# Keys and values of four token blocks moved to the head of an eight-core encoder block

## The edit

The eight KV tiles are sent twice. The first copy (KV0) now leads the program: with each tile PE forms the keys and values of the core's own two blocks and of chunks 0 and 1 (24 matmuls on a tile instead of 12 of QG). QG, AB and the second copy follow, the latter for chunks 2 to 13 only. The rotation, the weighting and the states of these four blocks move with them. The columns of x^T come two at a time, the first half of tile 0 is the first transfer, the own rows follow tile 4, both Sines come earlier, and PE's warm-up is 14 matmuls instead of 20. On VectorE the first 18 taps now stand ahead of the rotation of chunk 2, the first chunk of the loop. The number of matmuls of the projections is the same.

```diff
-QG, AB, KV, XK, WO, XV_A, XQ, XV_B, XO, MLP = 0, 8, 16, 24, 32, 40, 44, 52, 56, 64
-N_TILES = 128
+KV0, QG, AB, KV, XK, WO, XV_A, XQ, XV_B, XO, MLP = 0, 8, 16, 24, 32, 40, 48, 52, 60, 64, 72
+N_TILES = 136
...
-        CONV_TAPS_UNTIL = 6
+        CONV_TAPS_UNTIL = 7
...
+            sp.dma_start(wraw[:, 0, 0:512], d["tiles"][0][:, 0:512]).then_inc(w_first, 16)
             sp.dma_start(first[:, :], d["first"]).then_inc(xth_in[0], 16)
-            sp.dma_start(wraw[:, 0, 0:512], d["tiles"][0][:, 0:512]).then_inc(w_first, 16)
+            sp.dma_start(two_raw[:, 0, :], d["xt_two"][:, 0, :]).then_inc(two_first, 16)
             sp.dma_start(wraw[:, 0, 512:1024], d["tiles"][0][:, 512:1024]).then_inc(w_full[0], 16)
...
+            load_columns(1, 1)
+            load_tile(KV0 + 1)
+            sp.dma_start(table[:, :], d["table"]).then_inc(cols_in, 16)
+            load_columns(2, 2)
...
             pe.wait_ge(consts, 4)
-            for _ in range(20):
+            for _ in range(14):
                 pe.matmul(ps[:, 0, 0:P], ones[:, :], ones[:, :], start=True, stop=True)
...
+            def opening_keys_values():
...
+                for c in range(2):
+                    pe.wait_ge(w_hi, c + 1)
+                    product(0, 2, c, high, whi)
+                    product(0, 3, c, high, whi)
+                    pe.wait_ge(xth_l, 1)
+                    product(0, 2, c, low, whi)
+                    product(0, 3, c, low, whi)
+                    pe.wait_ge(two_l, 1)
+                    for n in range(2):
+                        product(0, n, c, high, whi)
+                        product(0, n, c, low, whi)
...
+                pe.wait_ge(w_hi, HI_COUNT[KV0 + KT])
+                lo_ready(KV0 + KT - 1)
+                pe.wait_ge(xth_l, KT)
+                pe.wait_ge(two_l, KT)
+                for n in range(4):
+                    for k in range(KT - 2, KT):
+                        for x in (high, low):
+                            for c in range(2):
+                                product(k, n, c, x, whi)
+                        for c in range(2):
+                            ins = product(k, n, c, high, wlo, k == KT - 1)
...
+            opening_keys_values()
+            pe.wait_ge(rope_t, 6)
+            pe.wait_ge(v_ev, 2)
+            for k in range(KT):
+                tokens_by_columns(QG + k, [k], (4, 6, 5, 7), own_hi, own_lo, 2, k == 0, k == KT - 1)
...
+                    if p == 0 and j == 2:
+                        chunk_state(0)
+                        chunk_state(1)
                         turn_rms()
...
-            own_keys_values()
-            turn_queries_keys(0, 1)
-            for r in range(RC):
+            for r in range(2, RC):
                 keys_values(r + 2)
-                if r == 0:
-                    turn_queries_keys(2, 3)
-                if r:
+                if r == 2:
+                    turn_queries_keys(0, 1, 2, 3)
+                if r >= 3:
                     chunk_state(r - 1)
-                if r == 1:
+                if r == 3:
                     own_scores(0, 1)
...
-            for r in range(RC):
-                if r < 2:
-                    pool.wait_ge(qk_mm, 4)
-                else:
-                    pool.wait_ge(kvp_mm, r - 1)
+            for r in range(2, RC):
+                pool.wait_ge(kvp_mm, r - 1)
                 rope_add(4 + r, k_rot[r % 2])
-                if r == 0:
+                if r == 2:
                     pool.wait_ge(q_copy, 2)
...
+            for r in range(2):
+                if r == 1:
+                    chunk_weights(1)
+                dve.wait_ge(kv_mm, r + 1)
+                rope(r, ps[:, 4 + 2 * r, :], cos_t[:, r, :], sin_t[:, r, :])
+                weighted_values(r, 5 + 2 * r)
...
             for t in range(TT):
-                rope(t, q_rot[:, t, :], own_cs[:, 0, t, :], own_cs[:, 1, t, :])
...
+                rope(4 + t, q_rot[:, t, :], own_cs[:, 0, t, :], own_cs[:, 1, t, :])
+                split_low(30 + t)
+            split_low(32, 33)
...
-            turned_qk_low(0, 1)
-            taps_done = 0
+            def more_taps(start, count):
+                end = min(CT * TAPS, start + count)
+                for n in range(start, end):
+                    tap(n)
+                return end
+
+            taps_done = more_taps(0, 18)
             dve.wait_ge(dm_exp, 1)
-            dve.wait_ge(wx_exp, 1)
-            for r in range(RC):
+            for r in range(2, RC):
```

More of the change, by code:

```diff
@@ L327, in _ @@
             sp.dma_start(edge_rows, d["x_edge"]).then_inc(edge_in, 16)
-            for i in range(AB + 2, KV + 2):
+            load_tile(KV0 + 5)
+            load_rows(0)
+            load_columns(6, 2)
+            load_tile(KV0 + 6)
+            load_tile(KV0 + 7)
+            load_rows(1)
+            for i in range(QG, QG + 4):
                 load_tile(i)
[L330 to L333, removed]
+            for i in range(QG + 4, KV + 2):
                 load_tile(i)
-            load_chunk(1)
-            load_tile(XK)
-            load_tile(XK + 1)
-            for r in range(RC):
-                if r >= 2:
+            load_chunk(2)
+            load_chunk(3)
+            load_rows(2)
+            for i in range(KV + 2, XK + 2):
+                load_tile(i)
+            for r in range(2, RC):
+                if r >= 4:
                     load_chunk(r)
-                if r:
+                if r >= 3:
                     load_rows(r)
@@ L396, in rope_add @@
                 pool.tensor_tensor(dst, rt[0], rt[1], ALU.add).then_inc(rope_out, 1)
+            for r in range(2):
+                rope_add(r, k_rot[r])
             for t in range(TT):
[L399 to L404, removed]
+                rope_add(2 + t, k_own[:, t, :])
+            chunk_low(2)
+            chunk_low(3)
+            for t in range(TT):
+                rope_add(4 + t, q_rot[:, t, :])
             def sum_channels(src, n):
@@ L532, in _, with high, low, product @@
[L532 to L539, removed]
+            def opening_keys_values():
+                banks = ((4, 5), (6, 7), (0, 1), (2, 3))
+                def high(k, n):
+                    return two_hi[:, k, P * n:P * (n + 1)] if n < 2 else own_hi(k, n - 2)
+                def low(k, n):
+                    return two_lo[:, k, P * n:P * (n + 1)] if n < 2 else own_lo(k, n - 2)
+                def product(k, n, c, x, w, last=False):
+                    return mm(ps[:, banks[n][c], :], x(k, n), w[:, (KV0 + k) % SLOTS, 512 * c:512 * c + 512],
+                              start=(k == 0 and x is high and w is whi), stop=last)
+                for c in range(2):
[10 more added lines that the diff above has]
+                for c in range(2):
+                    pe.wait_ge(w_lo, c + 1)
+                    for n in range(4):
+                        ins = product(0, n, c, high, wlo)
+                ins.then_inc(w_used, 1)
+                for k in range(1, KT - 2):
+                    pe.wait_ge(w_hi, HI_COUNT[KV0 + k + 1])
+                    for n in (2, 3, 0, 1):
+                        if n == 2:
+                            pe.wait_ge(xth_l, k + 1)
+                        if n == 0:
+                            pe.wait_ge(two_l, k + 1)
+                        for x in (high, low):
+                            for c in range(2):
+                                product(k, n, c, x, whi)
+                    lo_ready(KV0 + k)
+                    for n in range(4):
+                        for c in range(2):
+                            ins = product(k, n, c, high, wlo)
+                    ins.then_inc(w_used, 1)
+                pe.wait_ge(w_hi, HI_COUNT[KV0 + KT])
+                lo_ready(KV0 + KT - 1)
+                pe.wait_ge(xth_l, KT)
+                pe.wait_ge(two_l, KT)
+                for n in range(4):
+                    for k in range(KT - 2, KT):
+                        for x in (high, low):
+                            for c in range(2):
+                                product(k, n, c, x, whi)
+                        for c in range(2):
+                            ins = product(k, n, c, high, wlo, k == KT - 1)
+                        if n == 3:
+                            ins.then_inc(w_used, 1)
+                        elif k == KT - 1:
+                            ins.then_inc(kv_mm, 1)
@@ L551, in turn_rms, with chunk_state @@
                 ins.then_inc(row_mm, 1)
+            def chunk_state(r):
+                bank = STATE_BANK[r % 2 if r < 2 else 2 + r % 2]
+                if r < 2:
+                    pe.wait_ge(rope_out, r + 1)
+                    pe.wait_ge(v_ev, r + 1)
+                    pe.wait_ge(q_ev, TT)
+                    pe.wait_ge(g_ev, 1)
+                else:
+                    pe.wait_ge(rope_out, r + 5)
+                    pe.wait_ge(v_ev, r + 3)
+                    if r < 4:
+                        pe.wait_ge(qk_lo, 4)
+                    else:
```

(111 more changed lines are left out.)

307 lines of the change are left out of this document (130 added, 177 removed).

## The program it belongs to

```python
def reference(x, mem, positions, ...):          # x (1, 2048, 1024), mem (1, 256, 1024), float32
    h = rmsnorm(x, mix_norm_w)
    proj = h @ w_in                              # 1024 -> q, k, v, gate (512 each), a, b (512 each)
    y_ret = retention_group(p_q, p_k, p_v, p_g, positions, decay_f, decay_b, gn_w, gn_b)   # 4 heads, both directions, rotary q and k
    y_conv = conformer_conv_group(p_a, p_b, conv_w, conv_b, ln_w, ln_b)                    # gate, 31-tap depthwise convolution, layernorm
    x = x + concatenate([y_ret, y_conv]) @ w_out
    x = x + memory_cross_attention(rmsnorm(x), rmsnorm(mem), w_xq, w_xkv, w_xo)
    x = x + square(relu(rmsnorm(x) @ w_ff1)) @ w_ff2
    return rmsnorm(x)
```

## Baseline

| what | value |
|---|---|
| time before, undisturbed runs | 582.77 and 582.9 us |
| the profiled execution | 582.93 us, span of the slowest core 581.1 us |
| cores, shortest to longest span | 579.9 to 581.1 us |
| busy: PE, DVE, ACT, POOL | 573.1, 410.3, 268.0, 222.2 us |
| chain of waits, by engine | PE 96%, DMA 1%, DVE 1%, ACT 1% |
| PE's waits, all | 1.1 us at the start (constants), 0.3, 0.2, 0.2 and 0.2 us |
| granted clock of PE, all stretches up to 560 us | 1.00 |
| first matmul of the projection begins | 8.16 us |
| DMA from 10 to 40 us | all engines busy, 312 to 350 GB/s |
| DMA from 60 to 120 us | share 0.15 to 0.21 |
| DVE `TENSOR_SCALAR` of 128x1024 float32 (L1281, at 17.36 us) | 0.69 us |
| GpSimd's waits for a rotation between chunks (L396) | 6 to 9 us each at 94 to 125 us |

### Profiler output for the unedited kernel

One profiled execution on the slowest core, in us unless ns is written; L12 is line 12 of the kernel. 1 busy time (PEld: TensorE's weight loads), 2 busy tenths in 40 slices (PEclk: granted clock), 3 DMA queues, 4 the chain that ended last, 5 costly groups with the idle time before them and its releaser, 6 DMA issues.

```text
span 581.1 us, 8237 instructions; the slowest of 8 cores (579.9 to 581.1 us)
## 1 busy us (share of the span) xinstructions
PE 573.1 (99%) x3316; PEld 501.0 (86%) x3316; DVE 410.3 (71%) x619; ACT 268.0 (46%) x414; POOL 222.2 (38%) x121
## 2 busy tenths in 40 slices
PE   9999999999999999999999999999999999999995
PEld 8799888888888888899988998889998988988974
DVE  3979848999999523655963777546786595695673
ACT  4798644111122212645352865445647156165253
POOL 3400055422224433239581033200753462471553
PEclk9999999999999999999999999999999999999999
DMA  7998302222332253487295544446566565656502
GB/s 227 330 324 276 104 1 72 73 73 73 107 110 73 74 145 94 141 219 236 89 274 181 177 150 120 136 144 186 183 188 188 188 186 184 188 186 190 163 1 73
DMA packets 25717, 89.03 MB, mean 153 GB/s; under 512 B 2864, under 2 KB 4144, under 8 KB 25552
## 3 DMA queue, kind: packets, MB, share of 16 engines
q1 hardware_dynamic: 25536, 88.32, 49.8%
q10 hardware_dynamic: 144, 0.20, 0.1%
HBM read 87.46 MB, written 1.05 MB: 152 GB/s over the span
## 4 chain that ended last, share of the span: by engine, by line
PE 96%; DMA 1%; DVE 1%; ACT 1%; SPq 0%; issue 0%; DVEq 0%
PE ps L607 18%; PE ps L478 18%; PE ps L485 9%; PE ps L609 9%; PE ps L891 5%; PE ps L892 5%; PE ps L898 5%; PE ps L498 4%; PE ps L504 4%; PE ps L499 4%; PE ps L576 3%; PE ps L626 2%; PE ps L927 2%; DMA wraw<-in_tiles 1%; PE ps L580 1%; PE ps L864 1%
## 5 line engine op out<-in xcount | busy, mean ns | idle before, releaser
L442 POOL TENSOR_TENSOR wraw_r<-wraw,whi 128x1024 fp32r<-128x1024 f32 x48 | 127.3, 2671 | 162.7 <-ACT whi L953 162.7
L607 PE MATMUL ps<-whi,chunk_reg_r 128*128 128x512 f32 x448 | 123.8, 398 | 0.0
L607 PEld LDWEIGHTS ps<-whi,chunk_reg_r 128*128 128x128 f32 x448 | 83.1, 188 | 19.5
L1231 DVE SCALAR_TENSOR_TENSOR wraw_r<-wraw,table,whi 128x512 fp32r<-128x512 f32 x80 | 91.9, 1216 | 4.8 <-ACT whi L953 4.7
L609 PE MATMUL ps<-wraw_r,chunk_reg_r 128*128 128x512 f32 x224 | 70.4, 395 | 0.0
L953 ACT ACTIVATE whi<-wraw 128x1024 fp32r<-128x1024 f32 x64 | 65.3, 1056 | 7.6 <-DMA wraw<-in_tiles 7.5
L1013 ACT ACTIVATE chunk_reg_r<-chunk_reg 128x1024 fp32r<-128x1024 f32 x14 | 14.8, 1060 | 106.7 <-DMA chunk_reg<-in_xt_rest 106.7
L891 PE MATMUL ps<-rope_reg_r,whi 128*128 128x256 f32 x256 | 62.1, 281 | 0.2 <-DVE rope_reg_r L1524 0.2
L892 PE MATMUL ps<-rope_reg_r,whi 128*128 128x256 f32 x256 | 62.0, 281 | 0.0
L396 POOL TENSOR_TENSOR rope_reg<-rope_reg 128x512 f32<-128x512 f32 x16 | 20.8, 1298 | 99.1 <-DVE rope_reg L1357 99.1
L478 PE MATMUL ps<-whi,chunk_reg_r 128*128 128x512 f32 x224 | 56.8, 395 | 0.0
(11 more groups left out here) (275 smaller groups left out, 1138.2 us busy)
## 6 DMA issues: line engine op xcount, KB each, us to landing
wraw<-in_tiles SPq DMA_DIRECT2D x127, 512.0 KB, 4.7
chunk_reg<-in_xt_rest SPq DMA_DIRECT2D x14, 512.0 KB, 5.0
rope_reg<-in_x_rest SPq DMA_DIRECT2D x14, 512.0 KB, 5.9
res<-in_x_own SPq DMA_DIRECT2D x2, 512.0 KB, 14.1
own_reg<-in_mem_t SPq DMA_DIRECT2D x1, 1024.0 KB, 8.9
rope_reg<-in_mem SPq DMA_DIRECT2D x2, 512.0 KB, 4.3
own_reg<-in_xt_halo SPq DMA_DIRECT2D x7, 144.0 KB, 8.9
wraw<-in_tiles SPq DMA_DIRECT2D x2, 256.0 KB, 4.4
```

Source lines behind the costliest of these rows:

```text
L442: pool.tensor_tensor(wlo[:, s, :], wraw[:, s, :], whi[:, s, :], ALU.subtract).then_inc(w_lo_pool, 1)
L607: mm(ps[:, pair + c, :], x, whi[:, s, 512 * c:512 * c + 512], start=(k == 0 and opening), stop=False)
L1231: dve.scalar_tensor_tensor(out=wlo[:, s, cut], in0=wraw[:, s, cut], scalar=norm_col(c), in1=whi[:, s, cut], op0=ALU.mult, op1=ALU.subtract ...
```

## Measured

Run time went up by 1.7%.

The kernel after takes 593.17 us (median) against 583.2 us of before: ratio 1.0173, interval 1.0162 to 1.0184. The profiled execution took 593.19 us; its slowest core spans 591.4 us, 10.3 us more than the 581.1 of before, and the other cores span 588.2 to 591.3 us.

A forecast was written before the change was run, and what follows sets the result against it. TensorE was taken to bound the kernel, almost without waits. The sum was 582.9 - 2.4 (opening) + 0.9 (wait at the loop's entry) = 581.4 us, put at 581.1 with room for a smaller wait; range 579.6 to 584.5 us.

The forecast's parts named there:

- 2.4 us won in the opening: Opening: shorter warm-up and 24 matmuls a tile bring the work that stood at 17.73 us to 15.3.
- 0.9 us given back at the entry of the chunk loop: Before chunk 4: new TensorE waiting of about 0.9 us, behind VectorE's rotation and GpSimd's work.
- the doubled tiles cost transfers and splits that have room: Opening: sending and splitting the KV tiles twice fits in spare time; no loss was put down for it.
- no wait after it: Opening: tile 0 done at 12.5 us, after which TensorE waits for no tile.
- the rotation ends about 19 us after the loop begins: Chunk loop, VectorE: chunk 2's rotation, behind 18 taps, ends about 19 us after the loop begins.
- 27.7 us against 26.8, a wait of 0.9 us: Loop entry: GpSimd's sum (1.3), query scaling (4.95) and low parts (2.44) end at 27.7 us; TensorE needs them at 26.8.
- The disputed term: VectorE ahead of chunk 2's rotation: first four taps cost about 1 us, not 7.64, as GpSimd should be idle.
- The warm-up: Start of TensorE: 28 warm-up instructions instead of 40, ending at about 6.4 us instead of about 8.2.
- 0.5 us of waiting: Opening: TensorE waits half a microsecond for tile 0's second half, with tile 0 done at 12.5 us.
- The other side: Before chunk 4: if four taps again cost 7.6 us, rotation slips 6.6 us, TensorE stands still, about 588 us.

## Review

### Why the prediction was wrong

The prediction said 581.1 us, 2.4 us won in the opening and 0.9 us given back at the entry of the chunk loop. The kernel took 593.2 us. **The main cause: the new order puts VectorE on TensorE's path, where it had room before.** It does so in two places.

- **Tiles 6 and 7, 6.0 us on the slowest core: the step "the doubled tiles cost transfers and splits that have room" and "no wait after it" failed.** The keys and values of four blocks now ask for tile 7 at 43 us, and there VectorE still had the four decay masks (4.67 us) ahead of the low part of tile 7. TensorE stood still for 3.17 us, and its clock fell to half for the next matmuls, which cost 2.8 us more. On all eight cores it went on 0.10 us after VectorE's second low part. With the masks moved behind chunk 1 alone the kernel took 590.4 us, and this wait and the half clock behind it were gone on every core; the rest of the 6.0 us didn't come back, since waits for transfers and for other splits took its place. With ScalarE's Sines moved instead it took 595.4 us, no gain.
- **The chunk loop, 5.2 us on the slowest core, the wait before chunk 4 being 3.3 of them and the half clock behind it 1.6.** The step that failed is the term "the rotation ends about 19 us after the loop begins" in the sum "27.7 us against 26.8, a wait of 0.9 us": it ended 21.0 us after, so the chain ended 29.8 us after, and TensorE needed it at about 26.6. The disputed term in it was nearly right: the first four taps, which had taken 7.6 us and were put at about 1, took 1.38. But VectorE came to them late, 12.1 us after the loop's first matmul. Two operations ahead of them were longer than elsewhere in the same run, by 2.0 us together: a pair of subtractions took 3.46 us, where one takes 1.24 in the median, and GpSimd's rotation sum, which VectorE waited for, 2.27 instead of 1.30. A slow clock after a wait wasn't in the sum either.
- **Behind that wait stands a lack of time up to chunk 7, where the taps have to end.** The taps need a and b, which now come behind the keys and values of four blocks: they begin at 123.1 us, before at 96.4, with 12 chunks left beside them instead of 14. An iteration of VectorE with 18 taps takes 12.7 us (rotations at 160.32 and 173.04), a chunk on TensorE 12.1 us (groups at 168.10 and 180.19), so VectorE can't catch up while it has taps. Before, its iterations took as long (rotations at 122.87 and 135.62), and TensorE never waited there. The half clock isn't the cause: with the Sines moved, four cores kept the full clock behind the same wait, and their loop took 152.7 us or more all the same. Moving GpSimd's work for chunk 4 forward left the loop at 152.3 us (ratio 1.0168; the one wait became five small ones). With no taps ahead of the loop, the masks moved, and the convolution ending one chunk later, the loop ran in 148.0 us with no wait listed, but the stretch behind it grew from 140.6 to 147 us and more, and the ratio was 1.0172. The rows put that second loss down to order and not to time: ScalarE idled 13.9 us for the normalised convolution, and VectorE 5.55 us just ahead of the rotation behind which it does it. With 21 taps an iteration and the old end of the convolution, that stretch came back to 141 us, and the loop took 154.2 us. Whether an earlier normalisation would have kept both gains, no run shows.
- **The opening: the mechanism was right and its size wrong.** A shorter warm-up and more matmuls on each tile were to win 2.4 us; 0.75 us were there at the 48th projection matmul. The warm-up was no part of that miss: it was put to end at 6.4 us (6.0 by the pitch of the kernel before), and the first projection matmul began at 5.81. The columns of the two chunks were one more thing that tile 0 needed: TensorE waited 1.9 us for them on the slowest core, where 0.5 us of waiting was forecast for tile 0's second half, and it did tile 0 by 13.65 us, not 12.5. With the own blocks' matmuls of tiles 0 and 1 first, on top of the moved masks and taps, the same point was reached 1.1 us earlier still on the slowest core, but the loop began only 0.4 us earlier in the mean: tile 5 waited for ScalarE's own rows and Sines instead.
- **The other side was named, but by another road.** A standstill before chunk 4, from four taps at 7.6 us, was given as the way to 588 us. It came, from late taps and not from slow ones, and it was less than half of the loss.

Not settled: why a core's first transfers land late. Which core is slowest differs by run, and with masks, taps, own blocks and Sines all moved the kernel took 590.2 us: by then the loop began no later in the mean than worked out for the kernel before (104.3 us against 104.4), and one core that began late (106.8 us) and the loop of some 154 us kept the time. No run gave all of the loss back, so the full account is worked out from the traces and not shown by one run.

### What to carry to other kernels

When matmuls that need helpers are moved to the front, write down for each helper engine what still stands in its queue ahead of the first operand that is needed earlier; a table that is needed much later can hold up a tile. Filler work such as the taps has a budget of time between its first input and its last reader; a reorder that moves its start 27 us back takes that from the budget, and in each of the three placements tried here (18 taps ahead of the loop; none ahead and one chunk more; none ahead and 21 a chunk) TensorE waited, in the loop or behind it. Put a wait of some microseconds in a stream without gaps down at up to twice its length, since the granted clock fell behind some of them here (3.2 us cost 6.0), and take the slowest of the cores for the start, not the mean.

### What the runs showed of the hardware that was not expected

- A single wait of TensorE of 3.2 to 3.3 us was followed by a granted clock of 0.50 (over 4 us) and of 0.62 (over 4.5 us): 2.8 and 1.6 us on top. The same wait doesn't always do it: with the Sines moved, 3.24 to 3.27 us before chunk 4 left the clock at 1.00 on four cores and brought 0.50 on the other four. In the kernel after, 1.86 us before tile 5 on core 0 brought 0.50, and 2.73 us before tile 6 on cores 2 and 5 left 1.00.
- Four waits of 4.2 to 4.5 us in sum, none over 1.3 us, on every core of the run with 21 taps an iteration, left the cores' mean clock at 0.997 to 1.000. They cost more than their listed length all the same: the loop took 154.1 to 155.3 us instead of 148.0 to 148.4, and on core 1 a step between two chunks with such a wait took 13.2 to 13.9 us instead of 12.1, for 0.80 to 1.24 us listed.
- VectorE and GpSimd slow each other: 18 taps took 12.14 us while GpSimd worked for 5.9 us beside them, and 7.79 us in the next iteration, with 0.8 us of GpSimd's; GpSimd's rotation sum took 2.27 us beside VectorE's split at 115 us, and 1.30 at 132 us beside VectorE's work on PSUM. The Trainium skill, "Trainium Architecture — The Big Picture", section "What this means for kernel authors", says that among the engines only the port pair shared by VectorE and GpSimd contends, as an exclusive lock. The trace agrees that the two contend; that it is a lock can't be read from the 4.35 us that the taps lost.
- The rate of DMA in the first 10 us differed from core to core, 140 to 192 GB/s in the kernel after against 185 to 200 before, where the transfers are other ones; the core that began late was not the same in each run.
